# Loading the tiles of x by halves, and odd tiles of five units into other buffers

### What does this kernel compute?

```python
def rms_norm(x, w):
    xf = x.astype(jnp.float32)
    y = xf * lax.rsqrt(jnp.mean(xf * xf, axis=-1, keepdims=True) + NORM_EPS)
    return (y * w.astype(jnp.float32)).astype(x.dtype)

def hybrid_layer(x, pre_w, post_w, w_in, ...):
    h = rms_norm(x, pre_w)
    proj = h @ w_in
    za, zb, zc, zd, gate = jnp.split(proj, SPLITS, axis=-1)
    ya = rwkv7_mixer(token_shift(za, mu), ...)      # recurrence, 64 tokens a chunk
    yb = swa_sink_attention(zb, sinks)
    yc = pool_mixer(zc, pool_w, pool_scale)
    yd = spatial_gating(zd, sgu_norm_w, sgu_w, sgu_b)
    y = jnp.concatenate([ya, yb, yc, yd], axis=-1) * jax.nn.silu(gate)
    return x + rms_norm(y @ w_out, post_w)

for l in range(2):                                  # x: (4, 2048, 2048) float32
    h = hybrid_layer(h, ...)
```

### What does the change do?

Each tile of x is loaded as two halves of 1024 columns, each with its own semaphore, and each is asked for once the half that stood in its place is free: for tile 0, when the output half that used that place is stored. "na" waits for one half at a time. In units 1, 2, 4, 6 and 8 the odd tiles go into the four work tiles tp, which are now one allocation, and tile i+2 is asked for at "nb" of tile i; tile 1 is asked for at "na" of tile 0 (in unit 8, whose rows are gathered by GpSimd, at "nb" of tile 0) and waits for the end of the preparation of the unit before. In units 3, 5 and 7 all tiles stay in xt. The gathers are by half rows too. The shifts of unit 1's norm steps in MOVES are set to 0.

```diff
+TWO_TILES = (1, 2, 4, 6, 8)
...
-    "nx": "-9 -3 -2 -2>> -2 0 -12 0",
-    "na": "-3<< -2 -1 -3 2 0> ...
-    "nb": "2 2 0 -3 2 -1 ...
+    "nx": "0 -3 -2 -2>> -2 0 -12 0",
+    "na": "0 0 0 0 2 0> ...
+    "nb": "0 0 0 0 2 -1 ...
...
-    "nt": "0 0 1 3 2< 2 0 7 1 2 ...
+    "nt": "0 0 0 0 0 0 0 0 1 2 ...
...
-    tp = [sb(top, "tp%d" % i, [128, 512]) for i in range(4)]
+    tpb = sb(top, "tpb", [128, 4, 512])
+    tp = [tpb[:, i, :] for i in range(4)]
...
+    def place_of(u, i, h):
+        return h + 2 * (i % 2) if u in TWO_TILES else h
+
     def xtile(u, i):
+        if u in TWO_TILES and i % 2:
+            return tpb[:].rearrange("p a t -> p (a t)")
...
     def act_na(q, e, it):
         _, u, i = it
-        q.wait_ge(d_xg if u in XROWS else d_x if u else d_x0[i], (u, i))
         t = NT.index((u, i))
         if u:
             q.wait_ge(p_nrm, NT[t - 1] + (1,))
+        else:
+            q.wait_ge(d_x0[i], (u, i))
         o0 = 4 * (t % 4)
         for h in range(2):
+            if u:
+                q.wait_ge((d_xg if u in XROWS else d_x)[place_of(u, i, h)], (u, i, h))
...
     def x_rows(q, u, i):
-        x_free(q, u, i)
-        rows_written(q, u, i)
-        gather(q, xt[:, :], table(u), IX["x", u, i]).then_inc(*d_xg.hit((u, i)))
+        for h in range(2):
+            x_free(q, u, i, h)
+            rows_written(q, u, i)
+            gather(q, xtile(u, i)[:, h * 1024:(h + 1) * 1024], table(u).rearrange("r (h d) -> (r h) d", h=2), IX["r", u, 2 * i + h])\
+                .then_inc(*d_xg[place_of(u, i, h)].hit((u, i, h)))
...
     def pool_nb(q, e, it):
         _, u, i = it
-        if u in XROWS and i < end_tile(u):
+        if u in XROWS and u in TWO_TILES:
+            for n in ((1, 2) if i == 0 else (i + 2,)):
+                if n <= end_tile(u):
+                    x_rows(q, u, n)
+        elif u in XROWS and i < end_tile(u):
             x_rows(q, u, i + 1)
...
-    def x_free(q, u, i):
+    def x_free(q, u, i, h):
         t = NT.index((u, i))
-        if t:
-            q.wait_ge(a_nrm, NT[t - 1] + ("xn", 1))
+        if u in TWO_TILES and i == 1:
+            q.wait_ge(v_pre, ("end", u - 1, 3))
+        elif u in TWO_TILES and i > 1:
+            q.wait_ge(a_nrm, (u, i - 2, "xn", h))
+        elif t:
+            q.wait_ge(a_nrm, NT[t - 1] + ("xn", h))
         if i == 0:
...
             if f is not None:
-                for m in (2 * ntile(f) - 2, 2 * ntile(f) - 1):
-                    q.wait_ge(d_o[m % 4], ("o", f, m))
+                m = 2 * ntile(f) - 2 + h
+                q.wait_ge(d_o[m % 4], ("o", f, m))

     def x_load(q, u, i):
-        x_free(q, u, i)
-        if state(u):
-            f = [f for f in (0, 1, 3) if UNITS[f][4] == UNITS[u][4]][0]
-            for m in (2 * i, 2 * i + 1):
+        for h in range(2):
+            x_free(q, u, i, h)
+            if state(u):
+                f = [f for f in (0, 1, 3) if UNITS[f][4] == UNITS[u][4]][0]
+                m = 2 * i + h
                 q.wait_ge(d_o[m % 4], ("o", f, m))
-        q.e.dma_start(out=xt[:, :], in_=x_rows_of(u, i)).then_inc(*d_x.hit((u, i)))
+            cols = slice(h * 1024, (h + 1) * 1024)
+            q.e.dma_start(out=xtile(u, i)[:, cols], in_=x_rows_of(u, i)[:, cols]).then_inc(*d_x[place_of(u, i, h)].hit((u, i, h)))
...
     def sp_nb(q, e, it):
         _, u, i = it
-        if i < end_tile(u) and u and u not in XROWS:
-            x_load(q, u, i + 1)
+        n = i + 2 if u in TWO_TILES else i + 1
+        if n <= end_tile(u) and u and u not in XROWS:
+            x_load(q, u, n)
+
+    def sp_na(q, e, it):
+        _, u, i = it
+        if i == 0 and u in TWO_TILES and u not in XROWS:
+            x_load(q, u, 1)
```

More of the change, by code:

```diff
@@ L650, in build @@
     d_alibi = sig("dma_alibi", 16)
-    d_x, d_sgub = sig("dma_x", 16), sig("dma_sgub", 16)
+    d_x, d_sgub = [sig("dma_x%d" % i, 16) for i in range(4)], sig("dma_sgub", 16)
     d_w = [sig("dma_w%d" % i, 16) for i in range(NP)]
@@ L654, in build @@
     d_ws = [sig("dma_w_stored%d" % i, 16) for i in range(NP)]
-    d_xg, d_mix, d_xc = sig("dma_x_rows", 16), sig("dma_mixed_params", 16), sig("dma_x_copy", 16)
+    d_xg, d_mix, d_xc = [sig("dma_x_rows%d" % i, 16) for i in range(4)], sig("dma_mixed_params", 16), sig("dma_x_copy", 16)
     d_xrg = [sig("dma_res_rows%d" % i, 16) for i in range(4)]
@@ L1955, in sp_fo @@
             res_load(q, u, m + 2)
-    SP_AT = {"pt": sp_none, "nx": sp_nx, "na": sp_none, "nb": sp_nb, "nt": sp_none, "ck": sp_ck, "lo": sp_none, "pp": sp_none, "rp": sp_none, "rs": sp_none, "rw": sp_none,
+    SP_AT = {"pt": sp_none, "nx": sp_nx, "na": sp_na, "nb": sp_nb, "nt": sp_none, "ck": sp_ck, "lo": sp_none, "pp": sp_none, "rp": sp_none, "rs": sp_none, "rw": sp_none,
              "ru": sp_none, "rh": sp_none, "gn": sp_none, "as": sp_none, "av": sp_none, "ao": sp_none, "ac": sp_none, "pw": sp_none, "pm": sp_none,
```

### Where does the old version spend its time?

How to read it: one execution, slowest core, us unless ns; L and a number is a source line. 1 busy time by engine, 2 the same in 40 slices (tenths; PEclk the granted TensorE clock), 3 DMA queues, 4 the chain that set the end, 5 groups by cost and what they waited for, 6 DMA issues and landing times.

```text
span 2073.2 us, 51445 instructions; the slowest of 8 cores (2034.3 to 2073.2 us)
## 1 busy us (share of the span) xinstructions
PE 1758.7 (85%) x19178; PEld 955.2 (46%) x19452; DVE 1105.3 (53%) x1940; ACT 984.5 (47%) x1762; POOL 559.1 (27%) x886
## 2 busy tenths in 40 slices
PE   5797886887888788989888899899779789889997
PEld 3244443344434344435544454455535666345443
DVE  2354562745237555575667555666544555764453
ACT  4453553432257643455666335456623565533441
POOL 2321322401033221121246214342430322410230
PEclk9899998999999999999999999999989999999999
DMA  9999949998996595596359846733963964382344
GB/s 229 215 222 230 206 123 184 167 190 183 184 233 180 168 195 151 173 222 220 121 176 208 174 115 192 241 112 115 218 217 113 323 231 157 122 275 95 115 173 185
DMA packets 92322, 381.10 MB, mean 184 GB/s; under 512 B 11648, under 2 KB 12288, under 8 KB 86144
## 3 DMA queue, kind: packets, MB, share of 16 engines
q1 hardware_dynamic: 69104, 256.55, 38.9%
q0 software_dynamic: 22976, 121.26, 30.7%
HBM read 397.29 MB, written 93.32 MB: 237 GB/s over the span
## 4 chain that ended last, share of the span: by engine, by line
PE 55%; DMA 14%; issue 11%; ACT 8%; DVE 7%; POOL 2%; another core or an unknown queue 1%; SPq 1%; DVEq 0%; ACTq 0%; POOLq 0%
PE dense L839 25%; PE dense L834 11%; PE solve L865 8%; PE comm L865 3%; PE dense L836 3%; DMA wsc_U<-sb_wbuf 2%; DMA sb_xt<-x 1%; DMA sb_wbuf<-w_in_p 1%; DMA sb_wbuf<-wsc_O 1%; DMA sb_xt<-x_scratch_a 1%; DMA sb_wbuf<-wsc_C 1%; PE comm L795 1%; ACT sb_xn L1085 1%; ACT L221 1%; DMA sb_xt<-out,sb_rows 1%
## 5 line engine op out<-in xcount | busy, mean ns | idle before, releaser
L839 PE MATMUL dense<-sb_hT,sb_wbuf 128*128 128x512 bf16 (+3 forms) x4441 | 963.7, 366 | 94.9 <-DMA sb_wbuf<-wsc_A 18.5
L839 PEld LDWEIGHTS dense<-sb_hT,sb_wbuf 128*128 128x128 bf16 x4608 | 431.4, 101 | 508.1 <-issue 148.7
L834 PE MATMUL dense<-sb_wbuf,sb_yT 128*128 128x512 bf16 x1337 | 318.3, 385 | 21.2 <-issue 9.1
L834 PEld LDWEIGHTS dense<-sb_wbuf,sb_yT 128*128 128x128 bf16 x1408 | 130.2, 99 | 163.7 <-issue 24.0
L865 PE MATMUL solve<-sb_PR 64*64 64x64 bf16 (+1 forms) x5632 | 149.1, 202 | 50.8 <-issue 19.9
L1414 DVE TENSOR_TENSOR sb_PR<-solve,sb_cb 128x512 bf16<-128x512 f32 x256 | 163.3, 682 | 44.6 <-PE solve L865 40.8
L865 PEld LDWEIGHTS solve<-sb_PR 64*64 64x64 bf16 x5632 | 128.1, 110 | 112.5 <-issue 111.4
L1767 POOL TENSOR_TENSOR sb_Hf<-sb_hs,sb_sC 128x256 f32<-128x256 f32 x64 | 44.0, 687 | 465.4 <-DVE sb_hs L1447 465.2
L1156 ACT ACTIVATE dense<-dense 128x512 f32<-128x512 f32 x88 | 51.2, 582 | 243.9 <-DVE sb_hT L1372 237.9
L1214 ACT CAST sb_PR<-solve 128x512 bf16<-128x512 f32 x160 | 93.7, 585 | 138.8 <-PE solve L865 126.0
L221 ACT ACT_TABLE_LOAD x118 | 151.4, 1283 | 3.1 <-PEq L525 1.1
(11 more groups left out here) (218 smaller groups left out, 2603.3 us busy)
## 6 DMA issues: line engine op xcount, KB each, us to landing
sb_wbuf<-wsc_O SPq DMA_DIRECT2D x80, 512.0 KB
sb_wbuf<-wsc_A SPq DMA_DIRECT2D x76, 512.0 KB
sb_wbuf<-w_in_p POOLq DMA_DIRECT2D x47, 512.0 KB, 18.0
wsc_O<-w_out_p POOLq DMA_DIRECT2D x32, 512.0 KB, 11.3
sb_wbuf<-wsc_C SPq DMA_DIRECT2D x20, 512.0 KB
sb_xt<-x SPq DMA_DIRECT2D x9, 1024.0 KB, 7.7
sb_wbuf<-wsc_X SPq DMA_DIRECT2D x17, 512.0 KB
sb_wbuf<-wsc_GA SPq DMA_DIRECT2D x16, 512.0 KB
```

Source lines behind the costliest of these rows:

```text
L834: mm = e.matmul(P[:, :], lhsT=yT[:, k, c * 128:(c + 1) * 128], rhs=wide(k), start=s_, stop=t_)
L839: mm = e.matmul(P[:, 0:m], lhsT=wt[:, k, :], rhs=hh[:, k, tn - m:tn], start=s_, stop=t_)
```

### How long did it take before?

| what | value |
| --- | --- |
| time, median of 3 | 2070.7 us (2069.17 to 2071.09) |
| the profiled execution's own time | 2074.91 us |
| its span, slowest core | 2073.2 us (the cores: 2034.3 to 2073.2) |
| TensorE matmul busy | 1758.7 us, 85% |
| VectorE, ScalarE, GpSimd busy | 53%, 47%, 27% |
| DMA | 381.10 MB, mean 184 GB/s |
| chain that ended last | PE 55%, DMA 14%, issue 11%, ACT 8%, DVE 7%, POOL 2% |
| of it, loads of xt from x, from the first scratch, by rows from out | 1% each |

### What did the forecast say?

The prediction took the kernel as bound by TensorE, busy 85% of the span. Waits of 5.6 + 3.6 + 2 + 2 = 13.2 us, 60% of them taken as 8 us, gave 2063 us, range 2053 to 2070 us.

### Did it help?

The kernel now needs 0.62% more time.

The change made the kernel slower. The whole change takes 2076.7 us (median of 14 runs) and the kernel before 2068.2 us in runs on the same chip; the ratio is 1.0062, with a 95% interval of 1.0033 to 1.0090. By the ratio that is 12.8 us more. Runs in which one die ran at a lower clock are left out of every ratio.

What follows compares the result with a forecast made beforehand.

Steps and rivals of the forecast that it cites:

- the doubled work on GpSimd: Ten gathered tiles: doubled descriptor work on GpSimd was held to be off the path, with no size given.
- make each transfer shorter: Unit 3, one buffer: halves start the first half 1.1 us sooner and make each transfer shorter; 2 us taken.
- The step on SyncE and the reset of unit 1's places: Unit 1's places, where DMA engines are full: nearly neutral, since SyncE already waits there for tile 0 to be scaled.
- the way to a slower kernel: SyncE waits for unit 0's preparation, holding back stores and first weights' casts: 10 us, less the gain, 2073 us; slower 0.11.
- The steps on the gain: Waits for x in units 2, 3 and 8: 13.2 us in sum, of which 60%, 8 us, was expected.
- unit 2's tile 2: Unit 2: tile 2 is asked for while tile 1 is ahead, in its own buffer; whole wait goes, 5.6 us.
- For tile 0: Unit 2: tile 0 comes by halves, only the second waits for the last store; two thirds of the wait, 3.6 us.
- For unit 3: Unit 3, one buffer: 5.88 us ScalarE wait, then 7.29 us of idle TensorE; halves were to save 2 us.
- For unit 8: Unit 8: the 2.52 us wait for gathered tile 1, now asked for without waiting for tile 0; 2 us taken.

### Why was the prediction wrong?

It forecast 2063 us, a gain, and a range of 2053 to 2070 us; measured was 2076.7 us, 0.62% slower than before.

**The main cause is the halves.** With everything else of the change kept and every tile whole, loads and gathers, the kernel ran at 0.9985 of before (0.9953 to 1.0017); with the halves it ran at 1.0062 (1.0033 to 1.0090). The two were run in different sets, each against the kernel before on the same chip. The difference, 0.0077 of 2068 us, is about 16 us. Some 11 us of it can be pointed at in the traces, as means over the cores:

- Gathers, about 7.5 us. The prediction called the doubled work on GpSimd "off the path". It isn't: a half gather holds GpSimd about as long as a whole one (1.04 and 0.94 us against 1.06), and the scaling of the recurrence's state stands behind it; in unit 5 it began 2.32 us after the first gather instead of 1.09. All five kernels with half gathers lost 2.7 to 3.7 us over unit 5's four tiles and 0.7 to 1.3 us over unit 7's two; the five with whole gathers lost at most 0.4 us in each. Where unit 8 also has its second buffer, three kernels with half gathers had -0.4, +1.0 and 0.0 us there, three with whole ones -2.3, -3.4 and -3.7 us. The means differ by 3.2, 1.0 and 3.3 us. The last is the least sure: with one buffer the same stretch gave -2.0 and +0.6 us with half gathers and -0.4 and -1.2 us with whole ones. The Trainium skill ("DMA: Bandwidth & Descriptors", section "SWDGE vs HWDGE vs iDMA") says that for a transfer issued from GpSimd, a core of that engine computes the descriptors in software; that GpSimd is held for about 1 us by a gather of either size agrees with this.
- VD weights (one group of columns of the input projection), about 3.2 us. The prediction said that halves "make each transfer shorter". They did not: on core 2 half tiles landed 8.8 us after their issue (median) and whole ones 8.4 us. In unit 2, where the DMA engines are full (a share of 0.9 and more), the fourth piece of VD is issued right behind a tile of x. Where the traces tell its landing, it took 9.8 to 16.7 us in the kernels with one buffer, with halves or without, 15.5 to 17.5 us and once 27.6 us with the second buffer and whole tiles, and 13.2 to 31.3 us with the second buffer and halves. In the whole change TensorE waited 6.1 to 11.0 us for it on four of the cores. Only the joint change does this to such a degree: with halves and the second buffer the mean wait was 1.8 to 4.8 us in four kernels, with whole tiles and the second buffer 0.9 us in two, with one buffer 0.0 us in five. In the 11 us after the second buffer's gain, the four lost 4.4 us on average and the two 1.2 us. That the piece comes late is measured; why halves make it later than a whole tile of the same bytes does is not shown. The Trainium skill (same page, section "Queues, rings and completion order") says that each DMA engine takes the descriptors of one issuing engine's ring in order; a piece that landed at 627.7 us behind two halves that landed at 617.2 and 618.4 us agrees, but the order is the same with whole tiles, and no run here changed it.

About 5 us of the 16 are not located; the intervals of the two ratios allow them to be nothing. The traces leave room for more than one reading here: between the trace of the whole change and that of the kernel with every tile whole, 9.9 us are there by 600 us already, ahead of the late VD weights and of all gathers, in a part of the kernel where traces differ by several us without a known reason.

The halves alone, with one buffer, ran at 1.0145, while the gathers by halves alone and the loads by halves alone ran at 1.0016 and 1.0017. The 1.0145, from four runs, is not explained, and the traces and not these times carry the split above.

**The step on SyncE and the reset of unit 1's places was partly wrong.** The prediction held both to be nearly neutral, since SyncE already waits at that place, and named the opposite as the way to a slower kernel. SyncE stood earlier and with other work behind it: before, it had issued all four stores of one group of weights by 117.6 us; now it stands with two of them not yet issued, and they go out at 137.5 and 140.5 us. GpSimd's casts wait for the stores, and the scale factors of x stand behind the casts. In the four kernels with unit 1's second buffer TensorE waited 26.3 to 28.8 us for scaled x in the first 300 us, in the seven others 23.5 to 24.2 us. The difference is two waits (means of the cores):

- One for tile 1, at 155 to 182 us, behind the stores that were held back: 2.0 us in the whole change, 1.2 us with whole gathers, 2.8 us with every tile whole, and 0.4 us where tile 1 was asked for later and one more store went out first. This is the mechanism that the prediction named, at up to 3 us instead of 10.
- One for tile 0, at about 135 us: 2.9, 2.6 and 2.4 us in the three kernels that have both the new places and loads by halves, and at most 0.1 us in all others. It stands behind the first two stores, which were not held back. In the six kernels with loads by halves these took 22.3 to 24.2 us to land, in the five with whole loads 17.4 to 19.3 us (means of the cores whose landings the traces tell). So this wait belongs to the halves, and may be a part of the 5 us that are not located. Why the halves make these stores land later is not shown.

Neither is the main cause: with unit 1 put back and the halves kept, the kernel still ran at 1.0052. In time the share of unit 1 is not settled (with whole tiles, 0.9985 with its second buffer and 0.9951 without, overlapping intervals). The new places alone cost nothing (1.0005), so holding the reset neutral was right by itself, and not together with the halves.

**The steps on the gain were right in kind, and three of the four were too large.** The sum was 13.2 us of waits, of which 8 us were taken. For unit 2's tile 2 it took 5.6 us: ScalarE's wait is gone, and every kernel with the second buffer gained 3.0 us there, neither more nor less, while those without gained nothing; with whole tiles 1.2 us of it was lost again at once. For tile 0 it took 3.6 us, since only the second half waits for the last store: the wait went from 5.45 to 4.42 us, 1.0 us. For unit 3 it took 2 us: ScalarE's wait went from 5.88 to 1.64 + 2.65 us, 1.6 us less, and TensorE's from 7.29 to 5.80, while its wait for the tile ahead grew from 0.86 to 2.32 us. For unit 8 it took 2 us: the wait of 2.52 us is gone, and with whole gathers the stretch gained 2.3 to 3.7 us. What is left without the halves and without unit 1 is a kernel at 0.9951 of before, 10 us faster. That this is near the 8 us that were taken for the gains is in part chance: two of the four gains rest on halves, which this kernel does not have, and of the 12.4 us by which its trace is ahead at the end, 10.2 are there at 600 us, before the wait for unit 2's tile 2 is saved.

### What carries over to other kernels?

Halving a transfer does not halve what it costs: count the time on the engine that issues it, and see what stands behind it in that engine's order, before calling the engine idle. In a stretch where the DMA engines are full, a load that is asked for sooner is put ahead of something; ask what, and whether that is what the busiest engine needs next. Judge a second buffer and a finer grain separately: here the second buffer in four units and whole tiles measured 0.5% faster than before, and with the halves the same kernel measured 0.5% slower.

### What was not expected of the hardware?

- A gather of 128 half rows took GpSimd 0.93 to 1.12 us in unit 5 (median 1.00, all cores of the whole change) and one of 128 whole rows, twice the bytes, 1.03 to 1.12 us (median 1.07, the kernel before).
- The first half of this kernel wanders. The kernel with only its gathers by halves has the same instructions as the kernel before up to unit 5, and yet in its trace the eight cores' mean lay between 3.9 us behind and 3.7 us ahead of it at points up to 1030 us. So a single trace tells nothing of a few us over a long stretch there; what repeated within 0.5 us from kernel to kernel were short stretches, such as the 3.0 us.
- Stores of weights landed later when tiles of x were loaded by halves: 22.3 to 24.2 us in six kernels, 17.4 to 19.3 us in five with whole loads, for the same two stores of the same size.
- The two parts of the halves, tried alone, gave 1.0016 and 1.0017, and both together 1.0145 (1.0093 to 1.0197), from four runs. That they should add up to so much was not explained.
